# One kernel, three edits: norm weight on turned rows, early mixer rows, block 0 waiting for its own PSUM tile

**Trace summary.** How to read it: one execution, slowest core, us unless ns; L and a number is a source line. 1 busy time by engine, 2 the same in 40 slices (tenths; PEclk the granted TensorE clock), 3 DMA queues, 4 the chain that set the end, 5 groups by cost and what they waited for, 6 DMA issues and landing times. The chain is left out here.

```text
span 1588.5 us, 25995 instructions
## 1 busy us (share of the span) xinstructions
PE 1383.0 (87%) x8618; PEld 1216.4 (77%) x8618; DVE 1151.7 (72%) x1626; ACT 817.7 (51%) x1437; POOL 209.9 (13%) x328
## 2 busy tenths in 40 slices
PE   4988998989989899898994899997449999999980
PEld 4887987979879798797982799985347878787860
DVE  4457796877968779687786454542739999999964
ACT  4343463534635346353452332422138999999961
POOL 1012030120301203012030000000200111111112
PEclk9888998989989899898995999999669999999995
DMA  6141623515235162351633825310678999999936
GB/s 191 41 127 55 167 72 93 157 54 169 67 97 152 54 169 67 101 148 54 173 90 129 247 63 171 117 54 19 273 257 310 371 371 372 370 374 374 373 117 238
DMA packets 191725, 273.99 MB, mean 172 GB/s; under 512 B 15661, under 2 KB 154117, under 8 KB 175252
## 3 DMA queue, kind: packets, MB, share of 16 engines
q1 hardware_dynamic: 179100, 248.36, 47.2%
q0 software_dynamic: 9536, 17.98, 3.2%
q10 hardware_dynamic: 3040, 7.03, 1.2%
HBM read 238.21 MB, written 52.48 MB: 183 GB/s over the span
## 5 line engine op out<-in xcount | busy, mean ns | idle before, releaser
L882 PE MATMUL pu<-xh,wh 128*128 128x304 f32 (+1 forms) x1280 | 297.2, 315 | 30.2 <-ACTq L720 28.6
L882 PE MATMUL pu<-xh,wl 128*128 128x304 f32 (+1 forms) x1280 | 282.2, 303 | 0.0
L882 PE MATMUL pu<-xl,wh 128*128 128x304 f32 (+1 forms) x1280 | 282.0, 303 | 0.0
L882 PEld LDWEIGHTS pu<-xh,wh 128*128 128x128 f32 x1280 | 208.7, 201 | 55.4 <-ACTq L720 30.6
L882 PEld LDWEIGHTS pu<-xl,wh 128*128 128x128 f32 x1280 | 210.4, 201 | 0.0
L882 PEld LDWEIGHTS pu<-xh,wl 128*128 128x128 f32 x1280 | 208.9, 200 | 0.0
L526 ACT ACTIVATE wh<-ring 128x1024 fp32r<-128x1024 f32 x80 | 84.4, 1055 | 226.8 <-PE pu L882 223.3
L1023 DVE SCALAR_TENSOR_TENSOR cacc<-a_p,gc,cacc 128x528 f32<-128x528 f32 x232 | 190.6, 822 | 5.0
L1742 DVE TENSOR_TENSOR W13l<-W,W13h 128x1024 fp32r<-128x1024 f32 x160 | 185.0, 1217 | 2.6 <-issue 0.3
L1726 ACT ACTIVATE W13h<-W 128x1024 fp32r<-128x1024 f32 x160 | 156.3, 1063 | 0.2 <-issue 0.2
L237 DVE TENSOR_TENSOR wl<-ring,wh 128x1024 fp32r<-128x1024 f32 x80 | 101.1, 1264 | 54.4 <-ACT wh L526 51.0
(11 more groups left out here) (396 smaller groups left out, 2633.6 us busy)
## 6 DMA issues: line engine op xcount, KB each, us to landing
W<-in_exp_w SPq DMA_DIRECT2D x100, 1024.0 KB, 7.4
ring<-in_w_in SPq DMA_DIRECT2D x80, 512.0 KB, 4.1
x<-in_exp_w SPq DMA_DIRECT2D x20, 1024.0 KB, 7.8
stage<-decay_rows SPq DMA_DIRECT2D x8, 1120.0 KB, 6.6
x<-in_state_ssm SPq DMA_DIRECT2D x16, 512.0 KB, 6.7
out_new_ssm_sample<-x SPq DMA_DIRECT2D x16, 512.0 KB, 5.7
wraw<-in_ssm_out_w SPq DMA_DIRECT2D x8, 1024.0 KB, 6.9
Ed<-decay_rows SPq DMA_DIRECT2D x32, 140.0 KB, 7.0
```

Source lines behind the costliest of these rows:

```text
L882: last = pe.matmul(u_cols(r, a, b), w[:, k % RING, j, :], x[:, j, a:b], start=(j == 0 and n == 0), stop=(j == KD - 1 and n == 2))
```

**Starting point.**

- median of 3 runs: 1589.34 us (1586.05 to 1589.49)
- the profiled execution: 1590.23 us, its span 1588.5 us, mean granted clock 0.915
- TensorE busy: 1383.0 us, 87% of the span
- VectorE busy: 1151.7 us, 72%
- ScalarE busy: 817.7 us, 51%
- GpSimd busy: 209.9 us, 13%

**Reference program.**

```python
u = rms_norm(x) @ w_in                                  # 1024 -> 10272 columns
y_a = silu(layer_norm(causal_dwconv(glu(u)))) @ conf_out_w + conf_out_b
y, h = ssd(silu(causal_dwconv(xbc)), dt, A, ...)         # chunks of 128, per head
y_b = (group_rms_norm((y + d_skip * xs) * silu(z)) * ssm_norm_w) @ ssm_out_w
x = x + (gates[0] * y_a + gates[1] * y_b) @ w_o
xn = x * lax.rsqrt(mean(x * x) + EPS) * norm_ffn_w
logits = xn @ router_w + router_b                        # group, then top 2 of 8 in it
x = x + sum over the two experts of w_e * (silu(xn @ w1_e) * (xn @ w3_e)) @ w2_e
y = rms_norm(x) * norm_final_w
```

**Change tried.** The diff has three parts. In the trunk, `free(0)` no longer asks for tile 9 of the group before (in the other PSUM tile), only for tile 8, the last reader of its own. At the end of the trunk two of the mixer's eight row pairs are loaded back into free space of `x1`, and the mixer splits its first weights in four quarters between the row pairs; its gate loads wait for the last row pair. In the routing the rows are scaled by `rstd` alone; the norm weight, as a column per partition, is multiplied in where turned rows are read out of PSUM, in the routing and in the expert stage. The split of expert 1's `W13` moves from the expert stage into the routing, VectorE's splits there wait until GpSimd has issued its ten scatters, the rows of the first expert tile are split while later rows are still being turned, and the load of expert 2's weights is issued behind the turning.

```diff
@@ -87,6 +87,15 @@
     nc.all_engine_barrier()
+
+
+EARLY = 2
+
+
+def early_rows(x1, n):
+
+    flat = x1[:, :, :].rearrange("p t d -> p (t d)")
+    return flat[:, 2 * D + 2 * T * n:2 * D + 2 * T * n + 2 * T].rearrange("p (i t) -> p i t", i=2)
@@ -189,7 +198,7 @@
             sem, ("s_xh", "s_xl", "s_wdh", "s_wdl", "s_wh", "s_wld", "s_ast", "s_yst", "s_wraw"))
-        s_h0 = sem("s_h0")
+        s_h0, s_early = sem("s_h0"), sem("s_early")
         s_st_conf, s_st_h, s_st_pk, s_st_pa, s_st_hp = map(
@@ -372,7 +381,12 @@
             results_out(G - 1)
+            sp.wait_ge(s_hs, 4 * G + 1)
+            sp.wait_ge(s_yst, 16 * (G - 1) + 1)
+            for n in range(EARLY):
+                sp.dma_start(early_rows(keep["x1"], n), keep["yrows"][n].rearrange("i p t -> p i t")).then_inc(s_early, 16)
             conv_out(G - 1)
+            sp.wait_ge(s_early, 16 * EARLY)
             sp.wait_ge(s_wraw, 32)
@@ -868,7 +882,10 @@
-                    pe.wait_ge(s_ufree, U0 + max(r, 1))
+                    if r:
+                        pe.wait_ge(s_ufree, U0 + r)
+                    elif not is_first:
+                        pe.wait_ge(s_ufree, U0)
@@ -1392,6 +1409,7 @@
                 "m_tan", "m_act", "m_ya", "m_gfree", "m_mg", "m_o", "m_x1", "m_ssq", "m_var", "m_sd"))
+        s_vh0, s_vl0 = sem("m_vh0"), sem("m_vl0")
         s_lin, s_rinv, s_sqf, s_ss, s_ac, s_wo = map(sem, ("m_lin", "m_rinv", "m_sqf", "m_ss", "m_ac", "m_wo"))
@@ -1400,6 +1418,18 @@
             return ps[:, UO + a:UO + b]
+
+        def y_rows(n):
+
+            return early_rows(x1, n) if n < EARLY else yraw[:, n % YR]
+
+        def yr_count(n):
+
+            return 16 * ((n - EARLY) // YR + 1)
+
+        def quarter(c):
+
+            return slice(4 * P * c, 4 * P * c + 4 * P)
@@ -1437,8 +1467,8 @@
-            for n in range(KD):
-                if n >= YR:
+            for n in range(EARLY, KD):
+                if n >= EARLY + YR:
                     sp.wait_ge(s_yl, n - YR + 1)
@@ -1452,6 +1482,7 @@
+            pool.wait_ge(s_yr[(KD - 1) % YR], yr_count(KD - 1))
             for n in range(2 * KD):
@@ -1472,8 +1503,14 @@
                     pe.wait_ge(s_ya, r - KD - 1)
-                pe.wait_ge(s_vl, m + 1)
+                if m:
+                    pe.wait_ge(s_vl, m + 1)
                 for j in range(K):
+                    if m == 0 and j % 4 == 0:
+                        if j < 12:
+                            pe.wait_ge(s_vl0, j // 4 + 1)
+                        else:
+                            pe.wait_ge(s_vl, 1)
                     if r in (0, KD):
@@ -1525,10 +1562,13 @@
-            high(0)
             for n in range(KD):
-                act.wait_ge(s_yr[n % YR], 16 * (n // YR + 1))
-                act.activation(yh[:, 2 * n:2 * n + 2, :], yraw[:, n % YR], ACT.Copy).then_inc(s_yh, 1)
+                if n % 2 == 0:
+                    act.activation(vh[:, 0, quarter(n // 2)], wraw[:, 0, quarter(n // 2)],
+                                   ACT.Copy).then_inc(s_vh0 if n < KD - 2 else s_vh, 1)
+                if n >= EARLY:
+                    act.wait_ge(s_yr[n % YR], yr_count(n))
+                act.activation(yh[:, 2 * n:2 * n + 2, :], y_rows(n), ACT.Copy).then_inc(s_yh, 1)
             high(1)
@@ -1604,10 +1644,16 @@
             dve.memset(ss2[:, :], 1.0).then_inc(s_ss, 1)
-            low(0)
             for n in range(KD):
+                if n % 2 == 0:
+                    if n < KD - 2:
+                        dve.wait_ge(s_vh0, n // 2 + 1)
+                    else:
+                        dve.wait_ge(s_vh, 1)
+                    q = quarter(n // 2)
+                    rest(vl[:, 0, q], wraw[:, 0, q], vh[:, 0, q]).then_inc(s_vl0 if n < KD - 2 else s_vl, 1)
                 dve.wait_ge(s_yh, n + 1)
-                rest(yl[:, 2 * n:2 * n + 2, :], yraw[:, n % YR], yh[:, 2 * n:2 * n + 2, :]).then_inc(s_yl, 1)
+                rest(yl[:, 2 * n:2 * n + 2, :], y_rows(n), yh[:, 2 * n:2 * n + 2, :]).then_inc(s_yl, 1)
             low(1)
@@ -1761,7 +1807,6 @@
         xs = sb("xs", [P, NT, D])
-        nw = sb("nw", [P, D])
         xT = sb("xT", [P, 2, KD, P])
@@ -1804,16 +1849,16 @@
             "r_cnt", "r_pos", "r_done"))
-        s_nw, s_x1 = sem("r_nw"), sem("r_x1")
+        s_nw, s_x1, s_issued = sem("r_nw"), sem("r_x1"), sem("r_issued")
         c_dve, c_pool = sem("r_dve"), sem("r_pool")
...
         def _(sp):
-            sp.dma_start(nw[:, :], A["norm_ffn_w"][0].partition_broadcast(P)).then_inc(s_nw, 16)
+            sp.dma_start(keep["nwe"][:, :], A["norm_ffn_w"][0].rearrange("(p k) -> p k", p=P)).then_inc(s_nw, 16)
             for a, b, w, bias in ((0, NGR, A["router_group_w"], A["router_group_b"]),
                                   (NGR, NL, A["router_expert_w"], A["router_expert_b"])):
-                sp.dma_start(wr[:, :, a:b], w[0].rearrange("(k p) n -> p k n", p=P)).then_inc(s_wr, 16)
+                sp.dma_start(wr[:, :, a:b], w[0].rearrange("(p k) n -> p k n", p=P)).then_inc(s_wr, 16)
                 sp.dma_start(rb[:, a:b], bias[0].partition_broadcast(P)).then_inc(s_rb, 16)
@@ -1848,6 +1893,7 @@
                         in_=xs[0:S, t, :], in_offset=None).then_inc(keep["sorted"], 16)
+            pool.sem_inc(s_issued, 1)
@@ -1859,8 +1905,8 @@
                     for q in range(4):
-                        last = pe.transpose(px[n % 2][:, P * q:P * q + S], xs[0:S, t, P * (4 * h + q):P * (4 * h + q) + P],
-                                            ident[0:S, 0:S])
+                        last = pe.transpose(px[n % 2][:, P * q:P * q + S],
+                                            xs[0:S, t, :].rearrange("s (p k) -> s k p", k=KD)[:, 4 * h + q, :], ident[0:S, 0:S])
                     last.then_inc(s_t, 1)
@@ -1888,6 +1934,7 @@
             down_high(act, keep, 0, 0)
+            up_high(act, keep, 1, 1)
@@ -1904,10 +1951,8 @@
                 S = OT[t][1]
-                dve.scalar_tensor_tensor(out=xs[0:S, t, :], in0=x1[0:S, t, :], scalar=keep["rstd"][0:S, t:t + 1],
-                                         in1=nw[0:S, :], op0=ALU.mult, op1=ALU.mult).then_inc(s_xs, 1)
-
-            dve.wait_ge(s_nw, 16)
+                dve.tensor_scalar(xs[0:S, t, :], x1[0:S, t, :], keep["rstd"][0:S, t:t + 1], None, ALU.mult).then_inc(s_xs, 1)
+
             normed(0)
@@ -1917,8 +1962,12 @@
                         dve.wait_ge(s_l, t - 1)
-                    dve.tensor_copy(xT[:, t % 2, 4 * h:4 * h + 4, 0:S],
-                                    px[n % 2][:, :].rearrange("p (q s) -> p q s", q=4)[:, :, 0:S]).then_inc(s_tf, 1)
+                    if n == 0:
+                        dve.wait_ge(s_nw, 16)
+                    dve.tensor_tensor(xT[:, t % 2, 4 * h:4 * h + 4, 0:S],
+                                      px[n % 2][:, :].rearrange("p (q s) -> p q s", q=4)[:, :, 0:S],
+                                      keep["nwe"][:, 4 * h:4 * h + 4].unsqueeze(2).broadcast_to([P, 4, S]),
+                                      ALU.mult).then_inc(s_tf, 1)
             dve.wait_ge(s_rb, 32)
@@ -2012,8 +2061,10 @@
+            dve.wait_ge(s_issued, 1)
             up_low(dve, keep, 0, 0)
             down_low(dve, keep, 0, 0)
+            up_low(dve, keep, 1, 1)
@@ -2033,6 +2084,7 @@
         ah, al = sb("ah", [P, 2, DE], F32R), sb("al", [P, 2, DE], F32R)
+        warm = sb("warm", [P, 1])
@@ -2110,8 +2162,8 @@
                 sp.dma_start(xg[t % NXG][0:S, :], keep["xs"][P * t:P * t + S, :]).then_inc(s_xg[t], 16)
+            sp.wait_ge(s_turn, ROUNDS)
             up(2, 0)
-            sp.wait_ge(s_turn, ROUNDS)
             down_load(sp, A, keep, 1, 1)
@@ -2220,7 +2272,8 @@
                     c = place(i + 1)
-                    split_up(i + 1, 1 - b)
+                    if not is_first(i):
+                        split_up(i + 1, 1 - b)
                 act.wait_ge(s_h, finished(i))
@@ -2233,12 +2286,23 @@
+            def first_rows(eng, even, odd):
+
+                eng.wait_ge(s_even, even)
+                eng.wait_ge(s_odd, odd)
+                rows(0, 0, 0)
+
+            act.activation(warm[:, :], ident[:, 0:1], ACT.Silu)
             for n in range(0, ROUNDS, 2):
...
                 out, w = xc_part(n)
-                act.activation(out, turned(n)[:, :, 0:w], ACT.Copy).then_inc(s_even, 1)
+                for q in range(4):
+                    k = 4 * (n % 2) + q
+                    last = act.activation(out[:, q, :], turned(n)[:, q, 0:w], ACT.Copy, scale=keep["nwe"][:, k:k + 1])
+                last.then_inc(s_even, 1)
+                if n == 2:
+                    first_rows(act, 1, 1)
             xc_done(act)
-            rows(0, 0, place(0))
             tiles(act, step)
@@ -2281,12 +2346,21 @@
+            def first_rows(eng, even, odd):
+
+                eng.wait_ge(s_even, even)
+                eng.wait_ge(s_odd, odd)
+                rows(0, 0, 0)
+
             for n in range(1, ROUNDS, 2):
...
                 out, w = xc_part(n)
```

(8 more changed lines are left out.)

**Forecast.** The prediction took TensorE to set the trunk's pace, with the wait for tile 9 the largest wait touched. Gains of 26 and 4 us less a loss of 1 made 29 us, so 1560 us, between 1549 and 1571.

**After the run.** Faster: a run takes 3.6% less time than it did.

The changed kernel took 1530.09 us (median of 4 runs, 1527.9 to 1531.44) against 1587.69 us for the kernel before (4 runs, 1584.74 to 1589.49): a ratio of 0.9638, 95% interval 0.9616 to 0.9659. That is 57.6 us faster, twice the 29 us that were forecast. The span went from 1588.5 to 1528.8 us, by 59.7 us. The page's slices of the kernel after (38.2 us each) show where to look first: PEclk, the granted clock, is 9 in nearly every slice of the trunk, where before nearly every second slice had an 8.

A forecast was written before the change was run, and what follows sets the result against it.

The forecast's parts named there:

- 26 us for the trunk: Trunk group boundaries: TensorE's 28.6 us wait for tile 9 goes, a small part returning on VectorE; 26 us gained.
- 4 us for the start of the mixer: Start of the mixer: last row pair about 5 us earlier, about 1 us taken back by early loads; 4 us gained.
- a loss of 1 us for the routing and first experts: Routing and first experts: earlier places and row split, but VectorE and barrier end later; about 1 us lost.
- the strongest way to a slower kernel: Trunk: VectorE can't keep up, the 28.6 us return; routing delays expert weights 6 us; 1592 us, chance of slower 0.03.
- rows there 5 us earlier: Start of the mixer: two of eight loads move ahead of the barrier, so the last pair comes about 5 us earlier.
- the early loads ahead of the barrier: End of the trunk: waiting for the early loads in front of the barrier takes back about 1 us.
- The first term: Routing: first scaling no longer waits 4.90 us for the norm weight, so places and scatters come about 4 us earlier.
- the wait of VectorE's splits for GpSimd's ten scatters: Routing: splits start behind the last scatter, 11.6 us in a row; VectorE and barrier end about 1160, not 1154.6 us.
- Splitting the first expert rows early: Start of the experts: the earlier split returns most of the 4.06 us in front of the first expert matmul.

**Why the prediction was wrong: the wait was priced as idle time only.**

The forecast was 1560 us with a range of 1549 to 1571; the kernel took 1530.09 us. The direction was right and the size was half of the measured one. All three terms were off: 26 us for the trunk (49 measured), 4 us for the start of the mixer (2), and a loss of 1 us for the routing and first experts (a gain of 8.5 to 12).

**The main cause.** In the trunk the products go in eight groups of ten blocks, and at each of the seven boundaries between groups TensorE stood until ScalarE had read out a PSUM tile that the next product, block 0, doesn't write. Letting it go on took 48.0 us off the kernel by itself (1540.59 us for the kernel before with this edit alone, against 1588.56 us). Of these, 28.6 us were the wait. Most of the others were the clock: around the seven boundaries the granted clock was at its low level of 0.50 for 85.3 us with the wait (13.7 us at four of them, 10.2 us at three), and for 13.7 us in the changed kernel (3.4 us at four, none at three). TensorE stood for about 19 of the 85.3 us and worked for 66; 66 us less the 13.5 us after the change are 52.5 us of work at half speed, which cost half of their time, 26 us. The trunk's stretch bears this out: it is 49.2 us shorter, 22.1 us in idle time (28.6 us less 5.1 us that came back as a wait on VectorE and 1.4 us elsewhere) and 27.1 us in busy time for the same 5446 matmuls. That idleness did this, and not the later start of block 0, was shown by filling the same gap with matmuls whose results are thrown away: block 0 began as late, the low level summed to 20.5 us where the idle wait put back made it 95.6 us, and the kernel took 1555.67 us against 1576.53 us. 21 us were won by doing useless work.

**The step that failed there.** The prediction took the wait off as 26 us (28.6 us less a little that returns) and priced nothing behind it. The mechanism, that block 0 needs only its own tile, was right; the term measured 47 to 49 us. The trace of before held the missing part: at the last boundary the stretch from 738 to 753 us had a granted clock of 0.50 to 0.62, and 11 of its 15 us lay outside the wait. The Trainium skill, "TensorE: Matmul & The Clock Gate", section "The HAM clock gate", says that "the default state is throttled, and activity releases the throttle". The trace agrees: at the last boundary the clock, which fell among or behind thin products of 4 columns, was back 3.4 us later where matmuls went on, and 13.7 us later where TensorE stood for 3.9 us in between. The section "Terms" of the same page of the Trainium skill prices throttled time at one minus the clock ratio, a half here; the sum above takes that half of the working time alone.

**VectorE as the next limit.** The prediction named it as the strongest way to a slower kernel: the 28.6 us would return as waits on VectorE. Most of them didn't: TensorE's wait on it in the closing sums grew by 5.1 us, and idle time of TensorE in the trunk fell from 83.0 to 60.9 us.

**The start of the mixer.** The forecast was a gain of 4 us: rows there 5 us earlier, less 1 us for the early loads ahead of the barrier. Measured from the trunk's end to `rstd` it was 1.95 us. From the last store of the trunk to the first row load of the mixer 7.69 us passed, where it had been 3.72 us, so the early loads cost 4 us and not 1; that term of the forecast was too small. The waits of the DMA queue show on what (us in total, times, longest), before and after: the last store landed later, with the two loads ahead of it in the same queue.

```profile
SPq L382 <- DMA conv_rows<-aout: 1.6, 1, 1.6
```

```profile
SPq L395 <- DMA conv_rows<-aout: 5.2, 1, 5.2
```

And the last row pair was split only 2.7 us earlier after the first load of the mixer (16.30 us for 18.99 us). From that load on the mixer was 5.9 us shorter all the same: TensorE began 3.2 us behind it and not 7.0, and its idle time fell from 17.4 to 11.0 us; which of the mixer's edits did it is not shown. In whole kernels the gain doesn't show: with the trunk's edit alone the kernel took 1540.59 us, with the trunk's and the mixer's 1541.7 us, though in these two the stretch from the trunk's end to `rstd` was 243.9 and 241.6 us.

**Routing and the first experts.** The forecast was a loss of 1 us; with this part undone the kernel took 11.6 us longer, and the two traces put it at 8.55 us from `rstd` to the end. The first term was right: places 4.25 us earlier for a forecast of 4 us. The step that failed was the wait of VectorE's splits for GpSimd's ten scatters. It was to push VectorE's end from 48.96 us behind `rstd` to 54 us and the barrier with it. But the splits began at 1092.27 us, while scatters were recorded until 1098.86 us. The semaphore increment behind them in GpSimd's program is recorded at 1088.3 us (its instruction, how many, duration, first and last start):

```profile
L1896 POOLq EVENT_SEMAPHORE  x1: 17/17/17, 1088.3 to 1088.3; - x1
```

So the guard held nothing back. VectorE ended 49.26 us behind `rstd` with 4.62 us more of work, and the loads of sorted rows followed its end by 0.81 us, where before they had followed by 3.27 us: before, something else than VectorE held them. GpSimd is the likely one, as ScalarE and TensorE had ended 19 us and more before: its last scatter ended 3.58 us ahead of the loads, and 5.66 us ahead of them in the changed kernel. No run tested it. Counted from `rstd`, the loads came 2.2 us earlier (50.1 us for 52.2), where the forecast had them some 5 us later. The Trainium skill, "Perfetto Trace Analysis", section "Sequencer-only Instruction", names two actors for an instruction of the sequencer alone, the sequencer and the semaphore mechanism. The trace agrees, with an increment 8.6 us ahead of the last scatter's start.

**What was right but too small.** Splitting the first expert rows early took the gap ahead of the first expert matmul from 4.06 to 0.58 us, as forecast. The clock gave something once more: the first tile's 24 matmuls took 7.7 us at a mean granted clock of 0.72 before and 5.7 us at 1.00 after. From the first turning of an expert tile to the end both kernels take the same, 398.28 and 398.23 us.

**What to carry to other kernels.**

A wait of TensorE is to be priced together with the granted clock behind it: read the clock in short stretches across the wait and add half of the working time that it keeps at the low level, here 26 us on 28.6 us of waiting. A wait on a count of released buffers should ask for the buffer that is written and no later one. Where such a gap can't be closed, work whose result is thrown away may pay, as 24 such matmuls at each boundary did here, by 21 us.

**What the runs showed that was not expected.**

The idle wait did not only hold the clock low, at some boundaries it also came ahead of the fall: in the kernel before, the clock was already low at four of seven boundaries when TensorE began to wait, and at three it was at full and fell 3.1 us into the wait. Without the wait, or with the gap filled, there was no low level at three of the seven. Where the clock fell among or behind the thin matmuls of 4 columns, the low level lasted 3.4 or 6.8 us where matmuls went on and 13.7 us where TensorE waited. Why it fell at some boundaries and not at others is not shown.

A semaphore increment written behind ten indirect DMAs on GpSimd was recorded 8.6 us ahead of the start of the last of them, so it does not say that they were issued as the profile records them.

A scaling of 128 x 1024 by one scalar for each partition took 0.74 us as a plain scalar operation of VectorE, against 1.27 us with a second tensor operand.
